# Stick-breaking attention: sums as two rounded products, and the causal mask of sums and weights as one more product per head

### Which function is being tuned?

```python
z = jnp.einsum("bqhgd,bkhd->bhgqk", q_blk, k_pre) * scale
mask = s_pos[None, :] < t_pos[:, None]
log1m = jnp.where(mask, jax.nn.log_sigmoid(-z), 0.0)
rev = lax.cumsum(log1m, axis=log1m.ndim - 1, reverse=True)
rev_excl = jnp.concatenate([rev[..., 1:], jnp.zeros_like(rev[..., :1])], axis=-1)
attn = jnp.where(mask, jnp.exp(jax.nn.log_sigmoid(z) + rev_excl), 0.0)
outs.append(jnp.einsum("bhgqk,bkhd->bqhgd", attn, v_pre))
...
h = h + mix          # mix = o @ w_out
h = h + hierarchical_moe(rms_norm(h, moe_norm[i]), ...)
```

### Which lines change?

The scores of two heads are issued side by side (first both large blocks, then both small ones), and a product of the identity with a "far" matrix (1e30 where masked, 0 elsewhere) is added to the two diagonal blocks of each head's scores. The 0/1 masks on VectorE and GpSimd are gone. VectorE splits each head's log(1 - beta) into a rounded high part and a rounded rest, and the triangular and all-ones matrices are rounded too, so a head's sums are four rounded products instead of three fp32 ones. Work goes by pairs of heads, the weights' exponential releases the values directly, and the first two blocks of the output projection are put between the last pairs, over the head pairs that are ready. The heads' output goes to another buffer (`oT`), and the iota of the routing is rebuilt after the attention.

```diff
-        soft = xkvT.rearrange("p k t -> p (k t)")[:, 0:1152].rearrange("p (b n) -> p b n", b=3)
-        soft_u = xkvT.rearrange("p k t -> p (k t)")[:, 1152:1920].rearrange("p (b n) -> p b n", b=2)
+        soft = region[:, 0:768].rearrange("p (b n) -> p b n", b=2)
+        soft_high = region_r[:, 768:1536].rearrange("p (b n) -> p b n", b=2)
+        soft_low = (region_r[:, 1536:1920], region_r[:, 4096:4480])
+        lower_r, ones_r = region_r[:, 1920:2048], region_r[:, 4480:4608]
+        far_r, ident_r = low_half[:, 0:P], low_half[:, P:2 * P]
...
 # GpSimd
-                    for hd in range(QH):
-                        pool.wait_ge(sem("attn_exp"), hd + 1)
-                        view = attn[:, hd % 4, :].rearrange("p (b n) -> p b n", n=P)[:, 0:3:2, :]
-                        pool.tensor_tensor(view, view, below[:, :].unsqueeze(1).broadcast_to([P, 2, P]), ALU.mult
-                                           ).then_inc(sem("attn_ready"), 1)
+                    pool.wait_ge(sem("rev_done"), QH)
+                    set_iota().then_inc(sem("blocks_set"), 1)
...
 # TensorE
+                    def scores(j):
+                        if j >= 2:
+                            pe.wait_ge(sem("attn_exp"), 2 * j - 2)
+                        pe.wait_ge(sem("qT_ready"), j + 1)
+                        for part in range(2):
+                            for m in range(2):
+                                rows = slice(64 * m, 64 * m + 64)
+                                k_, q_ = kT[rows, j // 2, :], qT[rows, j, :]
+                                b = bank[HEAD_BANKS[2 * (j % 2) + m]]
+                                if part == 0:
+                                    pe.matmul(b[:, 0:256], k_[:, 0:P], q_, start=True, stop=True)
+                                else:
+                                    pe.matmul(b[:, 256:384], k_[:, P:T], q_[:, P:T], start=False, stop=True,
+                                              skip_group_check=True)
+                        for m in range(2):
+                            b = bank[HEAD_BANKS[2 * (j % 2) + m]][:, 0:384].rearrange("p (b n) -> p b n", n=P)
+                            pe.matmul(b[:, 0:3:2, :], ident_r, far_r.unsqueeze(1).broadcast_to([P, 2, P]),
+                                      start=False, stop=True, skip_group_check=True).then_inc(sem("z_score"), 1)
+                    def reverse(j):
+                        for m in range(2):
+                            pe.wait_ge(sem("soft_ready"), 2 * j + m + 1)
+                            b = bank[HEAD_BANKS[2 * (j % 2) + m]]
+                            parts = (soft_high[:, m, :], soft_low[m])
+                            for part in parts:
+                                pe.matmul(b[:, 0:384], lower_r, part, start=False, stop=False,
+                                          skip_group_check=True)
+                            for low, part in enumerate(parts):
+                                ins = pe.matmul(b[:, 128:256], ones_r, part[:, 256:384], start=False, stop=(low == 1),
+                                                skip_group_check=True)
+                            ins.then_inc(sem("rev_done"), 1)
...
+                    for j in range(7):
+                        query(j + 1)
+                        scores(j)
+                        if j >= 1:
+                            reverse(j - 1)
+                        if j >= 2:
+                            values(j - 2)
+                    sb_out(0, range(4))
+                    scores(7)
+                    reverse(6)
+                    values(5)
+                    sb_out(1, range(4))
+                    reverse(7)
+                    values(6)
...
 # VectorE, a head
                         link(dve.scalar_tensor_tensor(out=s_, in0=bank[HEAD_BANKS[hd % 4]][:, 0:384], scalar=0.0,
-                                                      in1=soft_u[:, hd % 2, :], op0=ALU.min, op1=ALU.subtract,
-                                                      reverse1=True))
-                        view = s_.rearrange("p (b n) -> p b n", n=P)[:, 0:3:2, :]
-                        dve.tensor_tensor(view, view, below[:, :].unsqueeze(1).broadcast_to([P, 2, P]), ALU.mult
+                                                      in1=s_, op0=ALU.min, op1=ALU.subtract, reverse1=True))
+                        m = hd % 2
+                        if hd >= 2:
+                            dve.wait_ge(sem("rev_done"), hd - 1)
+                        link(dve.tensor_copy(soft_high[:, m, :], soft[:, m, :]))
+                        dve.tensor_tensor(soft_low[m], soft[:, m, :], soft_high[:, m, :].bitcast(F32), ALU.subtract
                                           ).then_inc(sem("soft_ready"), 1)
```

More of the change, by code:

```diff
@@ L37 @@
 PV_BANKS = (4, 7)
-SB_BANKS = (0, 5, 6, 7)
+SB_BANKS = (3, 6, 5, 4)
 EMB_BANKS = (0, 1, 2, 7)
@@ L239, in yoco_kernel @@
         xT = sb("xT", [P, KT, T])
+        region_r = rounded("region_r", [P, KT * SPAD])
         region = sb("region", [P, KT * SPAD])
@@ L312, in yoco_kernel @@
         v_sb = scr[:, 1024:1536].rearrange("p (c n) -> p c n", c=TT)
-        soft = xkvT.rearrange("p k t -> p (k t)")[:, 0:1152].rearrange("p (b n) -> p b n", b=3)
-        soft_u = xkvT.rearrange("p k t -> p (k t)")[:, 1152:1920].rearrange("p (b n) -> p b n", b=2)
+        soft = region[:, 0:768].rearrange("p (b n) -> p b n", b=2)
[3 more added lines that the diff above has]
+        far_r, ident_r = low_half[:, 0:P], low_half[:, P:2 * P]
+        oT = xh[:, :, :, :].rearrange("p c k q -> p (c k q)").rearrange("p (k t) -> p k t", k=KT)
         attn = scr[:, 1536:3072].rearrange("p (b n) -> p b n", b=4)
@@ L695, in _ @@
                 norm_scale(2 + 3 * layer)
-                if layer == 0:
-                    set_iota().then_inc(sem("blocks_set"), 1)
             norm_scale(6)
@@ L844, in _ @@
                     scale_rows(3)
-                    act.wait_ge(sem("blocks_set"), 3)
                     norm_gain(3, 6, xkvT)
@@ L860, in softplus @@
                         act.wait_ge(sem("z_score"), hd + 1)
-                        u = soft_u[:, hd % 2, :]
+                        u = soft[:, hd % 2, :]
                         if hd >= 2:
@@ L873, in attn_exp, with query_out @@
                                        ).then_inc(sem("attn_exp"), 1)
[L875 to L882, removed]
+                    def query_out(i):
                         act.wait_ge(sem("sbq_done"), i + 1)
@@ L886, in _ @@
                                        ).then_inc(sem("qT_ready"), 1)
[L887 to L890, removed]
+                    act.preload_act_table_set(exp_ln)
+                    query_out(0)
+                    for j in range(QH // 2 + 1):
+                        if j + 1 < KT:
+                            query_out(j + 1)
+                        for m in range(2):
+                            if j < QH // 2:
+                                softplus(2 * j + m)
+                        for m in range(2):
+                            if j >= 1:
+                                attn_exp(2 * j - 2 + m)
                 n = 1 + 3 * layer
@@ L1314, in values @@
                     def values(i):
-                        pe.wait_ge(sem("attn_ready"), 2 * i + 2)
+                        pe.wait_ge(sem("attn_exp"), 2 * i + 2)
                         if i >= 2:
@@ L1326, in values, with query @@
                         ins.then_inc(sem("pv_done"), 1)
[L1328 to L1342, removed]
+                    def query(i):
                         if i % 4 == 0:
-                            wait_chunk(pe, f"sq{cn}")
+                            wait_chunk(pe, f"sq{i // 4}")
                         if i >= 2:
@@ L1348, in _ @@
                             ins = pe.matmul(bank[Q_BANKS[i % 2]][:, 0:T],
-                                            chunk(f"sq{cn}")[:, k, P * (i % 4):P * (i % 4) + P],
+                                            chunk(f"sq{i // 4}")[:, k, P * (i % 4):P * (i % 4) + P],
                                             xT[:, k, :], start=(k == 0), stop=(k == KT - 1))
                         ins.then_inc(sem("sbq_done"), 1)
-                        if i >= 2:
-                            head_step(i - 2)
@@ L1354, in _, with sb_out @@
-                    for hd in range(KT - 2, QH + 4):
-                        head_step(hd)
-                    for j in range(4):
-                        c, half = divmod(j, 2)
-                        wait_chunk(pe, f"so{half}")
-                        by_token(bank[SB_BANKS[j]][:, :], xT, chunk(f"so{half}"), c, sem("sb_out_done"),
-                                 wait=None if j else lambda k: pe.wait_ge(sem("sbo_ready"), k + 1))
+                    def sb_out(j, ks):
+                        c, half = divmod(j, 2)
+                        for k in ks:
+                            pe.wait_ge(sem("sbo_ready"), k + 1)
+                            ins = pe.matmul(bank[SB_BANKS[j]][:, :], oT[:, k, P * c:P * c + P],
```

(57 more changed lines are left out.)

### What did one profiled run look like?

The page is one execution under the profiler, slowest core; times in us unless marked ns, Lnnn a source line. Parts: engine busy times, 40 slices in busy tenths (PEclk is TensorE's granted clock), DMA queues, the critical chain, the costliest instruction groups (busy, mean ns, idle before and its releaser), DMA issues.

```text
span 911.9 us, 13862 instructions
## 1 busy us (share of the span) xinstructions
PE 873.0 (96%) x5081; PEld 566.2 (62%) x5081; DVE 377.5 (41%) x899; ACT 278.9 (31%) x567; POOL 82.8 (9%) x163
## 2 busy tenths in 40 slices
PE   8999999999999999999988899999999999999896
PEld 5798988664566555555554488764665555555543
DVE  3585868470464332233323411441743332333234
ACT  3335352441163222222222133640622122222221
POOL 6000000000001101100101000220011011010000
PEclk9999999999989999999999989999999999999999
DMA  9825200322379999999999963100499999999931
GB/s 314 300 96 185 94 1 11 140 93 93 160 301 372 419 422 419 422 421 422 422 415 370 423 230 135 59 1 8 177 396 420 422 421 419 423 420 423 413 138 46
DMA packets 60149, 247.69 MB, mean 272 GB/s; under 512 B 10720, under 2 KB 19648, under 8 KB 35392
## 3 DMA queue, kind: packets, MB, share of 16 engines
q1 hardware_dynamic: 60096, 246.98, 67.8%
HBM read 245.92 MB, written 1.05 MB: 271 GB/s over the span
## 4 chain that ended last, share of the span: by engine, by line
PE 76%; DMA 8%; SPq 6%; DVE 4%; ACT 4%; issue 1%; POOL 0%; DVEq 0%; POOLq 0%; ACTq 0%
PE bank L1458 18%; PE bank L1055 11%; PE bank L1481 9%; PE bank L1085 7%; DMA moe_w<-in_moe_w_up_dram 6%; PE bank L1492 4%; SPq L476 4%; PE bank L1348 3%; PE bank L1098 3%; PE bank L1262 3%; SPq L478 2%; PE bank L1203 2%; PE bank L1179 2%; PE bank L1424 2%; DMA wring<-in_w_kv_dram 2%
## 5 line engine op out<-in xcount | busy, mean ns | idle before, releaser
L1458 PE MATMUL bank<-moe_w,scr 128*64 128x256 f32 x1344 | 152.2, 379 | 5.1 <-DMA moe_w<-in_moe_w_up_dram 5.1
L1458 PEld LDWEIGHTS bank<-moe_w,scr 128*64 128x64 f32 x1344 | 98.4, 137 | 68.7 <-issue 27.1
L1085 PE MATMUL bank<-xT,wring 128*128 128x256 f32 x384 | 92.4, 381 | 0.4 <-DVE moe_w L1675 0.4
L2021 DVE TENSOR_TENSOR scr<-bank,scr 64x256 f32<-64x256 f32 x64 | 27.0, 422 | 155.0 <-ACT scr L931 95.5
L951 ACT ACTIVATE xh_part<-bank,row_w 128x512 fp32r<-128x512 f32 x64 | 44.0, 688 | 135.1 <-PE bank L1481 115.4
L1481 PE MATMUL bank<-moe_w,scr 128*64 128x512 f32 x352 | 83.9, 598 | 1.2 <-ACT scr L943 1.2
L1055 PE MATMUL bank<-wring,xT 128*128 128x512 f32 (+2 forms) x224 | 83.5, 533 | 1.1 <-ACT xT L721 1.1
L931 ACT ACTIVATE scr<-bank 64x256 f32<-64x256 f32 x64 | 24.3, 379 | 176.5 <-PE bank L1458 176.5
L1458 PE MATMUL bank<-wring,scr 128*64 128x256 f32 x640 | 72.7, 379 | 3.8 <-DMA wring<-in_moe_w_up_dram 3.8
L1085 PEld LDWEIGHTS bank<-xT,wring 128*128 128x128 f32 x384 | 68.8, 190 | 8.7 <-issue 1.2
L686 POOL COPY scr<-region 128x512 f32 x64 | 39.8, 622 | 371.0 <-PE bank L1458 331.7
(11 more groups left out here) (308 smaller groups left out, 1191.0 us busy)
## 6 DMA issues: line engine op xcount, KB each, us to landing
moe_w<-in_moe_w_gate_dram SPq DMA_DIRECT2D x44, 1024.0 KB, 17.5
moe_w<-in_moe_w_up_dram SPq DMA_DIRECT2D x44, 1024.0 KB, 19.5
moe_w<-in_moe_w_down_dram SPq DMA_DIRECT2D x44, 1024.0 KB, 18.4
wring<-in_moe_w_gate_dram SPq DMA_DIRECT2D x20, 1024.0 KB, 19.4
wring<-in_moe_w_up_dram SPq DMA_DIRECT2D x20, 1024.0 KB, 21.4
xT<-in_moe_w_down_dram SPq DMA_DIRECT2D x10, 1024.0 KB, 17.5
wring<-in_moe_w_down_dram SPq DMA_DIRECT2D x10, 1024.0 KB, 19.6
wring<-in_gdn_w_in_dram SPq DMA_DIRECT2D x8, 1024.0 KB, 11.8
```

Of the source, the lines that this page charges most:

```text
L1085: ins = pe.matmul(bank[j % 2][:, 0:T], chunk(source)[:, k, col:col + P], xT[:, k, :], start=(k == 0), stop=(k == KT - 1))
L1458: ins = pe.matmul(bank[4 + x][o:o + 64, 0:FE], rows, w[:, a, k, :], start=(k == 0), stop=(k == KT - 1), skip_group_check=True)
```

### How long did it take before?

| what | value |
|---|---|
| time, median of three | 912.18 us |
| profiled execution, own time / span | 913.62 us / 911.9 us |
| busy over the span: TensorE, VectorE, ScalarE, GpSimd | 873.0, 377.5, 278.9, 82.8 us |
| granted TensorE clock, mean of the span | 0.989 of full |
| 560 to 570 us (queries and heads): TensorE, VectorE, ScalarE, GpSimd busy | 10.00, 2.51, 4.41, 0.73 us |
| 590 to 600 us (heads alone): the same | 10.00, 6.94, 7.77, 3.31 us |
| VectorE, log(1 - beta) of a head (L1846) / its mask (L1850) | 558 / 787 ns |
| GpSimd, mask of a head's weights (L671) | 727 ns |
| ScalarE, a head's four passes (L864, L865, L866, L872) | 491, 523, 523, 475 ns |
| VectorE, a pair's output copied out of PSUM (L1857) | 414 ns |

### What did the forecast say?

TensorE's own work bounds the attention stage: a pair costs 1.0 + 0.3 + 1.2 + 0.8 = 3.3 us, eight 26.4 instead of 37. With 1 us of waits the stage falls from 93.8 to 83.5: 902.0 us, range 897.0 to 907.5.

### What happened to the run time?

The kernel now needs 1.2% less time.

The kernel takes 900.92 us (median of 9 runs, 898.20 to 908.44) where the kernel before took 912.21 us (median of 9, 910.74 to 914.59): ratio 0.9883, 95% interval 0.9857 to 0.9908. The profiled execution took 900.92 us itself, with a span of 899.2 us instead of 911.9.

The account below looks back on a forecast made before the run.

Parts of the forecast that it names:

- TensorE bounds the stage: Second query product to output projection's end: nearly all the chain is TensorE's own work, 92.8 of 93.8 us.
- 83.5 was forecast: Attention stage, through the output projection: falls from 93.8 to about 83.5 us, allowing 1 us of waits.
- 1 us of waits: Attention stage after the change: an allowance of 1 us for waits within the forecast 83.5 us.
- the forecast's unchanged terms: Attention stage: eight query products about 28 us and the output projection 27.68 us.
- Scores of 1.0 us a pair: Two heads' scores side by side on separate rows: 0.85 to 1.5 us a pair, likely 1.0, instead of 1.7.
- Sums of 1.2 us a pair: Sums as two rounded parts instead of fp32: 0.6 instead of 1.07 us a head, 1.2 a pair.
- Masks of 0.3 us a pair: Mask product of 256 rounded columns on TensorE: adds 0.11 to 0.2 us a head, 0.3 a pair.
- Waiting is thus about 1 us, so I expect little from the reordering of the output projection by itself: Attention stage before the change: about 1 us of 93.8 is waiting, so reordering the output projection alone gains little.
- ScalarE and VectorE stay below TensorE: Attention pairs: ScalarE 4.2 us and VectorE 3.4 us a pair, below the roughly 6.8 of a query and a pair.
- the path of about 5 us from scores to sums: Attention, each pair: the path from scores to sums, about 5 us, fits under the next query.
- the feared way to be slower: Scores don't overlap; VectorE's three passes delay each pair's sums 2 us beyond products' saving: near 920 us; slower 0.06.
- the gain reaches the end: After the attention stage: later expert loads start when the stage ends, so its gain should reach the kernel's end.

### Why was the prediction right, and where it failed?

The main cause, shown: in the attention TensorE was the bottleneck, and its work on a pair of heads fell from 4.6 to 3.17 us, eight times 1.45. The scores of a pair fell from 1.7 to 0.85 us and its sums from 2.14 to 1.09, and the mask products added 0.43. The first part is the placing of the scores: with two heads of 64 rows next to each other, both heads' four products take 0.85 us, as one head's two did. Putting each head's mask product behind its own scores, with no product added, lengthened the stage by 8.4 us and took the kernel to 908.65 us. The rounded sums are the second part: with fp32 sums put back the stage grew by 5.3 us and the kernel took 906.85 us. The third is the output projection put between the last pairs, without which 5.3 us of this gain would have been lost again.

- That TensorE bounds the stage held: after the change it is busy for all of 542.6 to 625.0 us, and the stage went from 93.77 to 82.15 us, where 83.5 was forecast (its terms, with 1 us of waits, add up to 83.1). Query products and the projection took 1.0 us more than the forecast's unchanged terms, and no wait was left of its 1 us.
- Scores of 1.0 us a pair, with a range of 0.85 to 1.5: 0.85, complete overlap. The forecast took this from the values, whose two heads share the array by columns (0.80 us for as many columns); by rows the overlap is as good.
- Sums of 1.2 us a pair: 1.09. The size fits, the reason only in part. All was put down to rounding; with the sums in fp32 but grouped by pairs they took 1.75 us, not the 2.14 of before, since each head's first sum product used to stand right behind scores on 64 rows (0.63 us there, 0.43 elsewhere), and now the mask products stand there. Rounding itself is worth 0.66 us a pair.
- Masks of 0.3 us a pair: 0.43, the term sized too low, which the smaller scores and sums made up for. The first product behind the scores pays about 0.2 us more, and that is now the mask. For the same reason taking the masks back to VectorE and GpSimd shortened the stage by 1.2 us only and left the time at 900.95 us. The masks' move off GpSimd is therefore not what made the kernel faster.
- "Waiting is thus about 1 us, so I expect little from the reordering of the output projection by itself": this step failed for the kernel that the change makes. The reading itself was close: the kernel before had 0.8 us of waits in the stage (the forecast's sum of queries, pairs and projection, 28 + 37 + 27.7, is 92.7 and not 92.8). But in the changed kernel, with the whole projection moved back behind the last values, the stage took 5.3 us more (the kernel 906.92 us): 4.1 us of waits for ScalarE's exponentials and VectorE's sums, and products at a lower granted clock (0.90 in that stretch) behind them. The 1 us was the wait of a kernel whose slow pairs covered the chain on the other engines; once the pairs are shorter, the chain sticks out: there it took 4.75 us (591.20 to 595.95) from the last pair's first mask product to the sums of its second head, and a pair has only 3.17 us of products. That the forecast's "1 us of waits" was not exceeded is therefore in part luck: it held only because the change contains the reordering that the forecast valued at little.
- That ScalarE and VectorE stay below TensorE, and that the path of about 5 us from scores to sums fits under the next query, held while queries run. A query product alone (3.65 us) is shorter than that path; it covers it together with a pair's products (3.17). TensorE was never idle there, so the feared way to be slower (no overlap, and VectorE's three passes holding up the sums) did not occur, and even with the masks put back on VectorE and GpSimd it waited only ahead of the first pair's sums.
- That the gain reaches the end held: from the gather to the end it is 258.3 us in both profiles. Beyond the stage's 11.6 us, the profiled executions differ by 1.1 us in the router, at a granted clock of 1.00 against 0.90, which the change does not explain: with the fp32 sums put back, or with a mask product between the two heads' scores, the same router took 17.2 us again.

### What carries over to other kernels?

Put products that use half of the array's rows next to each other, and move everything that uses all rows out from between them: here the same products took 1.28 or 2.33 us by that alone, the switches between 64 and 128 rows included. When work on the bottleneck gets shorter, look again at every chain on the other engines that it covered, and have independent work ready to fill in: a wait read in the kernel before is not the wait of the kernel after. Count a switch from 64 to 128 rows as a cost of its own (0.2 us here), which moves to the next product rather than going away when one product is dropped.

### What was not expected of the hardware?

- Products on the two halves of the rows overlapped fully even in a run that issued them head by head: 0.86 us for four, and the second head's large block started before the first head's small one. The Trainium skill, "TensorE: Matmul & The Clock Gate", section "The mechanism", says that products start strictly in program order and only weight loads are pulled ahead; the starts in this trace differ from the order in the kernel's code, and the measurement decides. The trace shows when products start, not the order in which the built program holds them.
- A 256-column fp32 product took 0.63 us as the first on 128 rows behind products on 64, and 0.43 us elsewhere. The Trainium skill, "TensorEngine Tiling (Array Packing)", section "Key Properties", says that changing the tiling mode drains TensorE; the 0.2 us here agree with that.
- The router behind the stage took 16.1 us in the profile of the changed kernel, 17.2 in that of the kernel before and 18.9 with the masks put back or with the projection last, with a granted clock of 1.00, 0.90 and 0.82 in turn: the clock was at its lower level, 1.2 instead of 2.4 GHz, for a part of the slower ones, and no run shows what made it fall. The start of the attention stage moved between 539.8 and 542.65 us too, though the experiments left what stands ahead of it unchanged. Differences of a microsecond or two between single executions of these kernels are therefore no evidence.
